# Two narrow projections with the weight held in column tiles: a two-layer hybrid attention and mixture-of-experts backbone

### Which function is being tuned?

```python
def mixers(h, lp, lam_init, ctx):
    p = h @ lp['w_in']                      # 1024 x 3600; the last 16 columns are mg
    naq, nak, nav, dfq, dfk, dfv, mq, mk, mv, mo, mg = jnp.split(p, in_splits(), axis=-1)
    ...
    gates = (mg.reshape(B, L, 4, ML_HEADS).transpose(2, 0, 3, 1).astype(F32)
             + lp['ml_gate_b'].astype(F32)[:, None, :, None])
    ...

def moe(h, lp):
    t = h.reshape(-1, shp[-1])
    s = jax.nn.sigmoid((t @ lp['w_router']).astype(F32))       # 1024 x 32
    _, idx = lax.top_k(s + lp['b_router'].astype(F32), TOP_K)
    ...
    hid = jax.nn.silu(jnp.einsum('td,edf->tef', t, lp['w_exp1'])) * jnp.einsum('td,edf->tef', t, lp['w_exp3'])
    routed = jnp.einsum('tef,efd->td', hid * gates[:, :, None], lp['w_exp2'])
    shared = (jax.nn.silu(t @ lp['w_sh1']) * (t @ lp['w_sh3'])) @ lp['w_sh2']
    return (routed + shared).reshape(shp)
```

### What was edited?

The narrow weight becomes the stationary operand, in four column tiles of 32 columns each, and the tokens move: feature chunk k goes to column tile k mod 4, so two chunks add up in each tile, and the result is four partial sums, each of 32 rows by 384 tokens, in the four quarters of one PSUM bank. VectorE copies that bank to SBUF. A second, small product per token tile (the copied parts stationary, a 128x32 selector moving) adds the four parts and turns the result back to tokens by columns. For the gates the weight is padded to 32 columns, and the second product stands behind the first projection; for the router it stands behind the first `back`, and writes bank 1 instead of bank 0.

```diff
+        def narrow(pe, bank, w, hT):
+            for t in range(T):
+                pe.wait_ge(S["hT_s"], 4 * (t + 1))
+                pe.wait_ge(S["hT_v"], 4 * (t + 1))
+                for k in range(KC):
+                    j = 32 * (k % 4)
+                    mm = pe.matmul(PS[j:j + 32, bank, t * P:(t + 1) * P], w[:, k, :], hT[:, k, t * P:(t + 1) * P], start=(k < 4), stop=(k >= 4))
+            return mm
+
+        def narrow_sum(pe, bank, parts, n):
+            for t in range(T):
+                mm = pe.matmul(PS[:, bank, t * n:(t + 1) * n], parts[:, t * P:(t + 1) * P], cst[:, C_SEL:C_SEL + n], start=True, stop=True)
+            return mm
...
-                wtail = sb("wtail", [P, KC, 16], ctx=sec)
+                wtail = sb("wtail", [P, KC, 32], ctx=sec)
+                tail_parts = PT[:, 0, :]
...
-                        for t in range(T):
-                            pe.wait_ge(S["hT_s"], 4 * (t + 1))
-                            pe.wait_ge(S["hT_v"], 4 * (t + 1))
-                            for k in range(KC):
-                                mm = pe.matmul(PS[:, 6, t * 16:(t + 1) * 16], hT[:, k, t * P:(t + 1) * P],
-                                               wtail[:, k, :], start=(k == 0), stop=(k == KC - 1))
-                        mm.then_inc(S["tail_mm"], 1)
+                        narrow(pe, 6, wtail, hT).then_inc(S["tail_part"], 1)
...
                                 project(u, t, t == T - 1)
+                                if u == 0:
+                                    pe.wait_ge(S["tail_low"], 1)
+                                    narrow_sum(pe, 7, tail_parts, 16).then_inc(S["tail_mm"], 1)
...
+                        dve.wait_ge(S["tail_part"], 1)
+                        dve.tensor_copy(tail_parts, PS[:, 6, 0:T * P]).then_inc(S["tail_low"], 1)
...
-                        for t in range(T):
-                            pe.wait_ge(S["hT_s"], 4 * (t + 1))
-                            pe.wait_ge(S["hT_v"], 4 * (t + 1))
-                            for k in range(KC):
-                                mm = pe.matmul(PS[:, 0, t * NE:(t + 1) * NE], hT[:, k, t * P:(t + 1) * P], wr[:, k, :],
-                                               start=(k == 0), stop=(k == KC - 1))
-                        mm.then_inc(S["rt_mm"], 1)
+                        narrow(pe, 0, wr, hT).then_inc(S["rt_part"], 1)
...
-                        for i in range(4):
+                        back(0)
+                        pe.wait_ge(S["rt_low"], 1)
+                        narrow_sum(pe, 1, rt_parts, NE).then_inc(S["rt_mm"], 1)
+                        for i in range(1, 4):
                             back(i)
...
+                        dve.wait_ge(S["rt_part"], 1)
+                        dve.tensor_copy(rt_parts, PS[:, 0, 0:T * P]).then_inc(S["rt_low"], 1)
```

More of the change, by code:

```diff
@@ L51 @@
 SLOTF = 2048
-C_ID, C_IOTA, C_TRIU, C_ONES, C_THR, C_ROW, C_TOK, C_TAB = 0, 128, 512, 640, 768, 773, 774, 784
+C_ID, C_IOTA, C_TRIU, C_ONES, C_THR, C_ROW, C_TOK, C_SEL, C_TAB = 0, 128, 512, 640, 768, 773, 774, 784, 816
 T_MF, T_MB, T_COL, T_COS, T_SIN, T_LAM, T_SEL, T_N = 0, 128, 256, 320, 384, 448, 452, 964
@@ L70, in constants @@
     c[:, C_TOK:C_TOK + T] = P * np.arange(T)[None, :] + p[:, None] - NOBODY
+    c[:, C_SEL:C_SEL + 32] = p[:, None] % 32 == np.arange(32)[None, :]
     c[:, C_TRIU:C_TRIU + P] = p[:, None] < p[None, :]
@@ L178, in program @@
             "ssq_ready", "rstd_ready", "xn_ready", "xn_tr", "hT_s", "hT_v",
-            "tail_mm", "proj_mm", "proj_ev",
+            "tail_part", "tail_low", "tail_mm", "proj_mm", "proj_ev",
             "lf_ready", "rows_tr", "rows_v", "cols_mm",
@@ L196, in program @@
             "sig_e", "gate_ready", "mix_ready", "mix_tr", "mixT", "out_mm", "x_done",
-            "rt_mm", "rt_e", "mask_ready", "pos_mm", "back_tr", "back_high", "back_ev",
+            "rt_part", "rt_low", "rt_mm", "rt_e", "mask_ready", "pos_mm", "back_tr", "back_high", "back_ev",
             "sh_mm", "sh_silu", "sh_hid", "sh_tr", "sh_trev", "sh_low", "sh_down", "sh_done",
@@ L1011, in ada_col @@
                             dve.sem_inc(S["ada_col"], 1)
+                        dve.wait_ge(S["tail_part"], 1)
+                        dve.tensor_copy(tail_parts, PS[:, 6, 0:T * P]).then_inc(S["tail_low"], 1)
                         dve.wait_ge(S["prm_in"], 48)
                         dve.wait_ge(S["tail_mm"], 1)
-                        v(dve.tensor_tensor(gt, PS[:, 6, 0:48].rearrange("p (t g) -> p t g", t=T),
+                        v(dve.tensor_tensor(gt, PS[:, 7, 0:48].rearrange("p (t g) -> p t g", t=T),
                                             prm[:, None, B_GB:B_GB + 16].to_broadcast([P, T, 16]), ALU.add))
@@ L1297, in program @@
                 s_, sel, gtm, eq, cum, mask = (rt[:, i] for i in range(6))
+                rt_parts = rt[:, 2:6].rearrange("p i t e -> p (i t e)")
                 xgs, hTe = (ring[:, 1, 0:D], ring[:, 2, 0:D]), ring[:, 1, D:2 * D].rearrange("p (k n) -> p k n", k=KC)
@@ L1425, in _ @@
                         act.wait_ge(S["rt_mm"], 1)
-                        act.activation(s_.rearrange("p t e -> p (t e)"), PS[:, 0, 0:T * NE], ACT.Exp, scale=-1.0).then_inc(S["rt_e"], 1)
+                        act.activation(s_.rearrange("p t e -> p (t e)"), PS[:, 1, 0:T * NE], ACT.Exp, scale=-1.0).then_inc(S["rt_e"], 1)
                         for t in range(T):
@@ L1898 @@
     put("w_in", blocks(w_in[:, :, 0:3584], 7))
-    put("wtail", w_in[:, :, 3584:3600].reshape(DEPTH, KC, P, 16).transpose(0, 2, 1, 3))
+    wtail = np.zeros((DEPTH, P, KC, 32), np.float32)
+    wtail[..., 0:16] = w_in[:, :, 3584:3600].reshape(DEPTH, KC, P, 16).transpose(0, 2, 1, 3)
+    put("wtail", wtail)
     put("w_out", blocks(inputs["w_out"], 2))
```

### Where does the old version spend its time?

The page is one execution under the profiler, slowest core; times in us unless marked ns, Lnnn a source line. Parts: engine busy times, 40 slices in busy tenths (PEclk is TensorE's granted clock), DMA queues, the critical chain, the costliest instruction groups (busy, mean ns, idle before and its releaser), DMA issues. The chain is left out here.

```text
span 1415.7 us, 15381 instructions
## 1 busy us (share of the span) xinstructions
PE 1293.7 (91%) x5671; PEld 645.6 (46%) x5671; DVE 582.8 (41%) x1279; ACT 296.7 (21%) x661; POOL 134.6 (10%) x130
## 2 busy tenths in 40 slices
PE   3999999978899999999959999997979999999994
PEld 0533345465464444444435444556454444444442
DVE  0133322366244444444451432338326344434344
ACT  1211222331211111121122122342121121112110
POOL 0003100041000000000010130013010000000000
PEclk8899999989998999999978999997989999999997
DMA  7777755320194999999965141110057799999995
GB/s 313 312 309 274 267 229 208 150 90 16 61 416 164 423 424 423 423 424 421 375 237 227 65 133 60 60 60 15 1 217 330 292 422 421 424 423 422 403 361 236
DMA packets 55849, 372.66 MB, mean 263 GB/s; under 512 B 8910, under 2 KB 9550, under 8 KB 27614
## 3 DMA queue, kind: packets, MB, share of 16 engines
q1 hardware_dynamic: 47346, 351.36, 61.4%
q0 software_dynamic: 8144, 19.94, 4.0%
q10 hardware_dynamic: 290, 0.43, 0.1%
HBM read 373.76 MB, written 6.86 MB: 269 GB/s over the span
## 5 line engine op out<-in xcount | busy, mean ns | idle before, releaser
L780 PE MATMUL PS<-ringA,hT 128*128 128x512 f32 x672 | 301.6, 604 | 1.1 <-DMA ringA<-in_w_in 0.8
L1571 PE MATMUL PS<-raw,ringB 128*64 128x512 f32 x1184 | 265.8, 602 | 1.0 <-DMA raw<-in_w_up 0.8
L780 PEld LDWEIGHTS PS<-ringA,hT 128*128 128x128 f32 x672 | 126.7, 193 | 168.0 <-issue 167.5
L1821 DVE TENSOR_TENSOR acc<-acc,PS 128x512 f32<-128x512 f32 x222 | 142.8, 684 | 145.4 <-PE PS L1549 140.0
L1571 PEld LDWEIGHTS PS<-raw,ringB 128*64 128x64 f32 x1184 | 82.7, 138 | 165.4 <-issue 161.4
L1577 PE MATMUL PS<-rawd,ringB 128*64 128x512 f32 x592 | 135.2, 598 | 0.7 <-ACT ringB L1464 0.7
L1549 PE MATMUL PS<-yh,PTb 128*128 128x512 f32 x222 | 104.1, 469 | 11.2 <-DVEq L1855 5.4
L1405 POOL DMA_INDIRECT ringB<-h_rows,idxi x41 | 40.8, 996 | 588.3 <-DVEq L1764 509.2
L1549 PE MATMUL PS<-yl,PTb 128*128 128x512 f32 x222 | 89.6, 404 | 0.0
L946 PE MATMUL PS<-ringA,hT 128*128 128x512 f32 x192 | 84.1, 594 | 4.7 <-ACT hT L717 4.7
L1831 DVE SCALAR_TENSOR_TENSOR ringB<-PS,gs,ringB 128x256 f32<-128x256 f32 x37 | 17.9, 484 | 165.3 <-ACT ringB L1461 165.3
(11 more groups left out here) (290 smaller groups left out, 1360.1 us busy)
## 6 DMA issues: line engine op xcount, KB each, us to landing
raw<-in_w_up SPq DMA_DIRECT2D x64, 2048.0 KB, 18.1
rawd<-in_w_down SPq DMA_DIRECT2D x64, 1024.0 KB, 17.3
late<-in_w_ada SPq DMA_DIRECT2D x30, 1024.0 KB, 6.6
ringA<-in_w_in SPq DMA_DIRECT2D x28, 1024.0 KB, 7.0
raw<-in_w_up SPq DMA_DIRECT2D x56, 512.0 KB, 8.5
rawd<-in_w_down SPq DMA_DIRECT2D x28, 512.0 KB, 7.6
gate<-in_w_ada SPq DMA_DIRECT2D x10, 1024.0 KB
raw<-in_w_ada SPq DMA_DIRECT2D x4, 2048.0 KB, 13.2
```

The costliest lines, as they stand in the source:

```text
L780: mm = pe.matmul(PS[:, proj_bank(u), :], hT[:, k, t * P:(t + 1) * P], ring[:, s, c * 512:(c + 1) * 512], start=(k == 0), stop=(k == 7))
L1571: mm = pe.matmul(PS[half_of[i], 0, :], hTe[:, k, half_of[i]], raw[:, b, i, k, :], start=(k == 0), stop=(k == KC - 1))
L1821: return dve.tensor_tensor(at, at, PS[:, 6 + half, :], ALU.add)
```

### How long did it take before?

| | |
|---|---|
| time, median of 3 runs | 1422.93 us (1417.32 to 1429.62) |
| the profiled execution's own time | 1417.5 us |
| its span | 1415.7 us |
| its mean granted TensorE clock | 0.952 of full |
| TensorE matmul busy | 1293.7 us, 91% |
| VectorE busy | 582.8 us, 41% |
| ScalarE busy | 296.7 us, 21% |
| DMA mean rate | 263 GB/s over the span |

### Did it help?

Faster: a run takes 0.95% less time than it did.

| | before | after |
|---|---|---|
| median of 10 runs each | 1424.45 us | 1410.8 us |
| ratio, 95% interval | | 0.9905 (0.9883 to 0.9927) |
| profiled execution: own time, span | 1417.5, 1415.7 us | 1412.01, 1410.2 us |
| TensorE matmul busy | 1293.7 us | 1284.1 us |
| VectorE busy | 582.8 us | 585.1 us |

The kernel became 0.95% faster: 13.6 us by the medians. The two profiled executions stand only 5.5 us apart: the profiled one of before (1417.5 us) is among its fastest, and point 4 of the part on why shows where part of the gain was lost again in the one of after. One execution of after that took 2301.52 us at a clock of 0.675 is left out of the ratio.

The account below looks back on a forecast made before the run. TensorE was taken as the limit, then hT; net 3 us at the gates and 1.4 us at the router per layer, twice that 9 us, less 2 to 3 us for the clock, about 7 us: 1416 us, range 1407 to 1425.

Parts of the forecast that it names:

- The overlap of the column tiles: Gates and router: four 128-column instructions side by side take 0.11 to 0.24 us, ending 0.5 to 2 us after hT.
- The second product and the copy: Both places: six added instructions cost about 0.7 us, more at the lower clock; VectorE's copy hides behind TensorE's work.
- The clock: Projection behind the gates: it runs at clock 0.50, so work moved forward gains only half, taking 2 to 3 us off.
- The saving by overlap: Narrow products: about 4 us saved per layer at the gates and 2 us at the router, before the second product.
- The rival of the prediction: Narrow products: no overlap at 128 columns, or hT pauses keep the clock low; about 1430 us, slower at 0.04.
- The gain does last: Router: its 1.4 us per layer should last, as the expert stretch's loads wait for the first pair and start earlier.

### Why the time was in range, and which term was mis-sized

**Main cause.** The kernel became 13.6 us faster (1424.45 to 1410.8 us, ratio 0.9905) because TensorE, which goes without a gap from the narrow product into the work behind it at the head of each section, gets through both sooner, for two reasons. One is the clock: within or behind the old product, with 16 or 32 moving columns per instruction, TensorE's granted clock fell to 0.50 in nine of ten cases, and behind one with 128 it stayed at 1.00 in all fourteen. This alone, with all instructions in one column tile and the second product still to pay, took 5.0 us off; with only the gates' 16 columns read eight times over in the old product it took 6.3 us off. The other is the overlap of the four column tiles: going from one tile to four was worth the other 8.5 us. The 5.0 and 6.3 have intervals of about 3 us each way, the 8.5 one of about 4. The second products, which only the overlap needs, last 0.74 and 0.86 us per layer, 3.2 us in all; charged to it, they leave about 8 us for the clock and 5 us for the overlap, an estimate from these figures.

**1. The overlap of the column tiles: right as a mechanism.** The prediction put four instructions with 128 columns at 0.11 to 0.24 us and the end of the product 0.5 to 2 us behind hT. Measured: 16 instructions in 0.65 us, the end 0.8 us behind hT at the gates, with TensorE idle 0.44 to 0.63 us before a token tile until VectorE had written it. In one tile the same 48 instructions took 5.43 us. The Trainium skill ("TensorEngine Tiling (Array Packing)", section Tiling Modes) says that different tiles can load weights and multiply in parallel; the trace agrees, with 0.65 us for 16 instructions in four tiles and 5.43 us for 48 in one. What the overlap saved in all was less than the prediction had; point 3 says why.

**2. The second product and the copy: nearly right.** Put at 0.7 us, it took 0.74 us at the gates; the copy of 0.56 us ran beside a projection. At the router it took 0.86 us and stands behind the first turning back, which hid the copy but for 0.3 us: from the turning back to the shared expert TensorE needed 2.8 us, and 1.8 us where the old product had left the clock at 1.00.

**3. The clock: the term that was mis-sized, and with the wrong sign.** The prediction saw the 0.50 behind the gates and took it for a fixed cost of the section's start: work moved forward would run at half speed and give back 2 to 3 us. But in the trace before, the clock stood at 1.00 from 40.5 to 43.5 us, in the first half of the old product, and fell to 0.50 after that. The low clock was a consequence of the product that the change replaces. In layer 1 the three projections behind the gates took 23.71 us before. They took 20.76 us when the old product merely moved 128 columns; the step behind them then came 5.1 us earlier, against 6.9 us for the whole change. At the router the prediction did not count the clock at all: the turning back and the start of the shared expert had 0.66 in both layers before (5 us each), and 1.00 after. So the router's head, forecast to gain 1.4 us per layer, gained 2.3 and 2.8 us between the two traces (a head is the time from a section's first instruction of the norm to a fixed step of TensorE behind the narrow product).

The saving by overlap was in turn put too high, for the prediction read it off an old product of 7.17 us, which the lower clock had stretched: with the clock at 1.00 the same product took 5.50 us. Between heads in which the clock did not fall, the new form gains 0.3 and 1.8 us at the gates (40.46 and 33.81 us with 128 moving columns in the old product, 40.15 and 32.03 us after) and 1.2 to 1.3 us per layer at the router (14.42 us with an old product that kept 1.00, 13.12 and 13.19 us after). That is 4.6 us in all, second product paid, where the prediction had about 9. It was near the truth at the router (1.4 us per layer) and far too high at the gates (3 us per layer). These are single traces, so an estimate. The sum came to 7 us, and 13.6 us were measured. That 1410.8 us lies within the 1407 to 1425 us is in part luck: two errors of opposite sign partly cancelled, and the range was wide, with no term in it for a gain by the clock.

What the clock did behind the product was not set by idle time. The Trainium skill ("TensorE: Matmul & The Clock Gate", section HAM oscillation) names long idle gaps of TensorE as what brings the lower clock. The clock ahead of the feed-forwards agrees: TensorE waits 7.0 us there for the norm, the clock falls in that wait, and the next work begins at 0.50. The fall behind the old product is something else, for the trace shows no gap there; the new product waits up to 0.63 us for hT, a short gap, and the clock stays up. The rival of the prediction, that the pauses for hT keep the clock low longer, did not happen.

**4. The gain does last, but a single pair of traces hides it.** The heads of the four sections add up to 15.5 us between the two traces (3.5, 6.9, 2.3 and 2.8), of which the spans keep 5.5: the feed-forward of layer 0 keeps all of its gain, the mixers of layer 1 keep 2.9 of 6.9 us, the other two sections nothing. The mixers of layer 0 took 349.83 us before and 349.71 us after, although their head was 3.5 us shorter. With only the gates changed, so with the same instructions in that section as after, they took 347.13 us. The clock from 320 to 340 us, in the mLSTM (a stage of the mixers far behind the change), in the traces before, after and with only the gates changed:

```profile
320.00:340.00 20.00, 17.40 (x86) 12.63 (x87) 12.43 (x28) 3.62 (x12) 4.71 (x6) 0.91 0.12 27
```

```profile
320.00:340.00 20.00, 18.82 (x75) 14.14 (x76) 10.70 (x22) 3.62 (x12) 4.72 (x6) 0.74 0.12 27
```

```profile
320.00:340.00 20.00, 18.38 (x85) 12.84 (x86) 12.34 (x26) 3.62 (x12) 4.71 (x6) 0.91 0.12 27
```

So the same code gets 0.74 in one execution and 0.91 in another. The last two traces, in which this section's instructions are the same, run alike to within 0.5 us until 325 us and are 2.6 us apart at 332 us. So a gain of 3 us can vanish in one trace. In layer 1 the expert stretch had 0.98 before and 0.96 after (1115 to 1410 us). Repeated runs do not lose the gain: with the gates alone changed it was 8.4 us (7.5 by the medians) and with the router alone 5.3 us (3.2 by the medians). The router's part is not taken back in the expert stretch, whose DMA is 0.96 busy in both traces in layer 0, as the prediction argued. Why the measured 13.6 us are some 2 us below the 15.5 us of the heads is open; the intervals, 3 us each way for the whole change, do not part it from chance.

**5. One wait that the prediction did not name.** In layer 0 TensorE now reaches the modulation steps behind the first projection before their rows of weights have landed. The list of waits of the changed kernel, mixers of layer 0 (waiting line, what it waited for, us in total, times, longest):

```profile
PE PS L236 <- DMA late<-in_w_ada: 1.9, 2, 1.4
```

With one column tile, where the product takes 5.43 us, this wait is absent. So the overlap gave layer 0's gates only 1.0 us (41.12 to 40.15 us) where it gave layer 1's 3.3 us (35.31 to 32.03 us).

### What carries over to other kernels?

A lower clock in the profile is not simply the state that a stage finds itself in: ask which instructions ran before it fell, because a change that replaces those instructions may remove it, and then the gain stands in the work behind. Here, with a full 128x128 stationary piece in float32, an instruction that moved few columns took as long as one that moved many (5.50 and 5.52 us for 48 with 16 and 128), so reading the few columns several times over is a one-line test of whether the clock is part of the cost. To size a gain of a few microseconds, measure the head of the stage in several traces and take the total from repeated runs with their interval: one pair of traces gave 5.5 us for a change of 13.6, and one experiment 5.0 us by the ratio but 3.2 by the medians. And before a time is read off as what a change will save, see at which clock it ran.

### What did the runs show of the hardware that was not expected?

- Within or behind a product of 48 instructions with 16 moving columns the granted clock fell to 0.50 in all four cases, with no idle time of TensorE in the trace; with 32 it fell in five of six; with 128, also by a repeated read of the same 16, it stayed at 1.00 in all fourteen. The same code far behind got 0.74 or 0.91 in different executions.
- A float32 instruction with a 128x128 stationary operand takes the same 0.11 us from start to start with 16, 32 or 128 moving columns at the higher clock (5.50, 5.47 and 5.52 us for 48).
- Four column tiles with 128 moving columns overlapped almost fully: 16 instructions in 0.65 us, of which a single instruction's own duration is 0.27 us, against 48 in 5.43 us in one tile.
